# An out-projection chunk with the products of the high half of the weights first

## The edit

In a chunk of `deproject` the order of the 24 products was, for each block of rows and each 128 tokens, high by high, high by low, low by high, behind waits for both halves of the weights. After it the chunk waits for the high half alone, does the 16 products with it, waits for the low half, and does the 8 products with that. The products, their operands and the signal at the end of the chunk stay.

```diff
                         pe.wait_ge(hi_ready, 4 * gp + c + 1)
+                        for k in range(QK):
+                            for t in range(NT):
+                                mm(out(t), x(hi, k, t), w_hi[:, c % 2, k, :], start=(c == 0 and k == 0), stop=False)
+                                mm(out(t), x(lo, k, t), w_hi[:, c % 2, k, :], start=False, stop=False)
                         pe.wait_ge(lo_ready, 4 * gp + c + 1)
                         for k in range(QK):
                             for t in range(NT):
-                                x_hi = hi[:, 4 * c + k, t * P:(t + 1) * P]
-                                x_lo = lo[:, 4 * c + k, t * P:(t + 1) * P]
-                                mm(out(t), x_hi, w_hi[:, c % 2, k, :], start=(c == 0 and k == 0), stop=False)
-                                mm(out(t), x_hi, w_lo[:, c % 2, k, :], start=False, stop=False)
-                                ins = mm(out(t), x_lo, w_hi[:, c % 2, k, :], start=False,
+                                ins = mm(out(t), x(hi, k, t), w_lo[:, c % 2, k, :], start=False,
                                          stop=(c == 3 and k == QK - 1))
                         ins.then_inc(w_used, 1)
```

More of the change, by code:

```diff
@@ L1349, in step @@
                             ready(c)
+                        x = lambda v, k, t: v[:, 4 * c + k, t * P:(t + 1) * P]
                         pe.wait_ge(hi_ready, 4 * gp + c + 1)
+                        for k in range(QK):
+                            for t in range(NT):
+                                mm(out(t), x(hi, k, t), w_hi[:, c % 2, k, :], start=(c == 0 and k == 0), stop=False)
+                                mm(out(t), x(lo, k, t), w_hi[:, c % 2, k, :], start=False, stop=False)
                         pe.wait_ge(lo_ready, 4 * gp + c + 1)
```

## The computation

```python
def _layer_ab(x, ln, w_in, sink, w_out):
    ...
    y = y * jax.nn.silu(z)
    return x + y @ w_out

def _layer_c(x, ln, w_in, rpb, w_out):
    ...
    y = y.reshape(b, s, C_WIDTH) * jax.nn.silu(z)
    return x + y @ w_out

def conv_ffn(h, w_up, conv_w, w_down):
    ...
    return (jax.nn.gelu(gate) * val) @ w_down

def second_block(...):
    ...
        x = x + mixed @ w_out[l]
        x = x + conv_ffn(rmsnorm(x, norm2_w[l]), ffn_up[l], ffn_conv_w[l], ffn_down[l])
    return rmsnorm(x, final_norm_w)
```

## Where the time went without the edit

| | us |
|---|---|
| time, median of 3 runs (2266.54 to 2269.53) | 2268.82 |
| the profiled execution's own time | 2265.74 |
| its span in the profile | 2263.5 |
| TensorE matmul busy | 2189.7 (97%) |
| VectorE busy | 1261.8 (56%) |
| ScalarE busy | 888.2 (39%) |
| mean granted TensorE clock | 0.989 |

### One profiled run, no edit

How to read it: one execution, slowest core, us unless ns; L and a number is a source line. 1 busy time by engine, 2 the same in 40 slices (tenths; PEclk the granted TensorE clock), 3 DMA queues, 4 the chain that set the end, 5 groups by cost and what they waited for, 6 DMA issues and landing times.

```text
span 2263.5 us, 36570 instructions
## 1 busy us (share of the span) xinstructions
PE 2189.7 (97%) x15751; PEld 2070.8 (91%) x15751; DVE 1261.8 (56%) x1265; ACT 888.2 (39%) x850; POOL 206.6 (9%) x242
## 2 busy tenths in 40 slices
PE   6999999999999998999999889999999999999997
PEld 6999998899999997789999878999989999899986
DVE  4555555544555555565588645565445655466554
ACT  4344334443333344453546324434333333333333
POOL 0101100002022110002000420001100011000200
PEclk9999999999999999999999999999999999999999
DMA  6755544555555546554554105555555555555553
GB/s 221 220 176 171 168 163 163 186 173 182 167 168 168 181 156 201 173 181 149 168 168 150 56 9 188 194 186 187 186 188 185 185 187 186 191 182 186 186 187 111
DMA packets 212140, 386.66 MB, mean 171 GB/s; under 512 B 26058, under 2 KB 29595, under 8 KB 211739
## 3 DMA queue, kind: packets, MB, share of 16 engines
q1 hardware_dynamic: 185552, 369.19, 49.6%
q10 hardware_dynamic: 26443, 15.30, 2.4%
HBM read 382.36 MB, written 4.00 MB: 171 GB/s over the span
## 4 chain that ended last, share of the span: by engine, by line
PE 90%; DVE 4%; ACT 3%; ACTq 1%; issue 1%; POOL 0%; DMA 0%; DVEq 0%; POOLq 0%
PE acc L1321 20%; PE acc L1323 20%; PE acc L1329 20%; PE acc L1356 8%; PE acc L1357 8%; PE acc L1358 7%; ACT w_hi L333 2%; DVE w_lo L696 1%; PE aux L1448 1%; ACTq L421 1%; PE aux L1426 1%; PE aux L1610 1%; PE aux L1619 1%; PE aux L1373 1%; PE aux L1437 1%
## 5 line engine op out<-in xcount | busy, mean ns | idle before, releaser
L696 DVE TENSOR_TENSOR w_lo<-raw,w_hi 128x2048 fp32r<-128x2048 f32 x348 | 810.9, 2331 | 795.9 <-ACT w_hi L333 795.2
L333 ACT ACTIVATE w_hi<-raw 128x2048 fp32r<-128x2048 f32 x348 | 666.1, 1915 | 1079.2 <-PE acc L1329 752.5
L1321 PE MATMUL acc<-act_hi,w_hi 128*128 128x256 f32 x2496 | 618.4, 288 | 8.5 <-ACT w_hi L333 8.5
L1323 PE MATMUL acc<-act_lo,w_hi 128*128 128x256 f32 x2496 | 608.9, 284 | 0.0
L1321 PEld LDWEIGHTS acc<-act_hi,w_hi 128*128 128x128 f32 x2496 | 481.5, 193 | 10.7 <-DVE act_lo L783 9.4
L1323 PEld LDWEIGHTS acc<-act_lo,w_hi 128*128 128x128 f32 x2496 | 481.7, 193 | 1.2
L1321 PE MATMUL acc<-ff_hi,w_hi 128*128 128x256 f32 x1536 | 372.9, 283 | 0.6 <-issue 0.6
L1323 PE MATMUL acc<-ff_lo,w_hi 128*128 128x256 f32 x1536 | 372.6, 281 | 0.0
L1329 PE MATMUL acc<-act_hi,w_lo 128*128 128x256 f32 x2496 | 325.8, 283 | 0.0
L1329 PEld LDWEIGHTS acc<-act_hi,w_lo 128*128 128x128 f32 x2496 | 310.8, 192 | 0.2
L1323 PEld LDWEIGHTS acc<-ff_lo,w_hi 128*128 128x128 f32 x1536 | 289.6, 189 | 0.1
(11 more groups left out here) (247 smaller groups left out, 1680.7 us busy)
## 6 DMA issues: line engine op xcount, KB each, us to landing
raw<-in_ffn_up SPq DMA_DIRECT2D x96, 1024.0 KB, 5.2
raw<-in_w_in_c SPq DMA_DIRECT2D x64, 1024.0 KB, 5.6
raw<-in_w_in_ab SPq DMA_DIRECT2D x52, 1024.0 KB, 5.1
raw<-in_ffn_down SPq DMA_DIRECT2D x48, 1024.0 KB, 5.1
raw<-in_w_in SPq DMA_DIRECT2D x40, 1024.0 KB, 5.1
raw<-in_w_out_ab SPq DMA_DIRECT2D x16, 1024.0 KB, 5.1
raw<-in_w_out_c SPq DMA_DIRECT2D x16, 1024.0 KB, 5.0
raw<-in_w_out SPq DMA_DIRECT2D x16, 1024.0 KB, 5.1
```

The lines of the kernel that those rows point to most:

```text
L333: copy = lambda out, in_, **k: nc.scalar.activation(out, in_, ACT.Copy, **k)
L696: tt(w_lo[:, c % 2], raw[:, c], w_hi[:, c % 2].bitcast(F32), ALU.subtract).then_inc(lo_ready, 1)
L1321: mm(out(j), w, hi[:, 4 * c + k, :], start=(c == 0 and k == 0 and j % 2 == 0), stop=False, skip_group_check=True)
L1323: mm(out(j), w, lo[:, 4 * c + k, :], start=False, stop=False, skip_group_check=True)
```

## Measured

About level: a run takes 0.23% less time than it did.

The changed kernel takes 2263.61 us (median of 13 runs, 2261.56 to 2264.73) against 2268.6 us (median of 13, 2264.67 to 2270.35): 5.0 us less, ratio 0.9977 with a 95% interval of 0.9969 to 0.9986. The profiled executions have spans of 2259.3 us after and 2263.5 us before.

What follows compares the result with a forecast made beforehand. TensorE, busy for 97% of the span, was taken to bound the kernel. Earlier starts of 2.43 + 2.44 = 4.9 us took 2268.8 to 2263.9 us; with the clock's effects weighed, the forecast was 2264.2 us, range 2260.5 to 2268.0.

Steps and rivals of the forecast that it cites:

- the steady chunks: Out-projection chunks run back to back: copy 1.92 us and subtraction about 2.3 us finish before the chunk begins; no gain there.
- TensorE waits in two chunks only: Third chunk of the first and of the second out-projection: the wait for the low half costs 18.7 us in all.
- 4.9 us in sum: TensorE starts 2.43 and 2.44 us earlier in the two waiting chunks, all of it on its chain.
- the 16 high products cover the subtraction: In the two waiting chunks, sixteen high products outlast the 2.3 us subtraction, so the wait for the low half is over.
- the rest of the two idle times: Idle times of 3.2 and 10.6 us remaining at the two waits are ScalarE's lateness and stay.
- The feared slower case: Low products change PSUM bank at every step; 3 ns more on each of 2304 products adds 7 us: 2271 us; slower 0.06.
- it might stay up behind the shorter first idle time: Behind the first wait: if the shorter idle time leaves the clock up, 2 to 3 us more come back.
- an earlier start might be partly eaten by a longer slow stretch: Behind the waits: if the slow stretch begins earlier but ends at the same moment, only some 1.3 us of each return.

## Review

### Why the prediction was right

The forecast was 2264.2 us, 4.6 us less than before; measured were 2263.61 us, 5.0 us less. The measured cause is that TensorE starts 2.3 us earlier in each of the two chunks in which it waited for the low half of the weights. With the change kept to one of these chunks the kernel gained 2.35 us, with the change kept to the other 2.1 us; in the 94 others alone it gained nothing that can be told from zero (2267.89 against 2267.78 us, ratio 0.9996 with 0.9986 to 1.0005). Both together gave 5.0 us, ratio 0.9977 (0.9969 to 0.9986).

- That the steady chunks give nothing, since both halves of the weights lie ready before they are wanted: right. From the third out-projection to the end, over 64 chunks, the traces before and after run at a constant distance of 4.16 to 4.18 us, and the new order with both waits still ahead of it took 2268.34 us, ratio 1.0001 (0.9992 to 1.001).
- That TensorE waits in two chunks only and can start there when the high half is done, 2.43 and 2.44 us earlier, 4.9 us in sum: right, to 0.1 us each. It started 0.11 us behind the high half, so 2.3 us earlier both times. The total wait fell by 4.9 us, from 18.7 to 13.8 us, of which 0.2 us come from ScalarE's transfer starts, which were that much shorter in the profiled execution.
- That the 16 high products cover the subtraction: right. The wait that the change adds in the middle of a chunk shows no idle time; in the second of the two chunks the low products began at 905.60 us, some 3.5 us after the half of the subtraction that they need.
- That the rest of the two idle times, said to be 3.2 and 10.6 us, is ScalarE's lateness: right, they measured 3.28 and 10.50 us. In the kernel before, ScalarE's copy began 0.10 us after its last transfer start in both places. With its 16 transfer starts spread over the chunks, the kernel with the old order took 2247.52 us, 20.7 us less, and the wait fell to 1.5 us.
- The feared slower case, 3 ns more for each product because the low ones change the PSUM bank at every step: it did not come. It would have added 7 us; the new order with both waits ahead of it added 0.6 us, with an interval that ends at 2.3 us. One product lasts 389 ns before and after.
- The clock: the prediction named two ways in which it could move the time at these two waits. That it might stay up behind the shorter first idle time was seen in the profiled execution of the changed kernel (0.39 us a product behind 3.28 us of idle time), and not in that of the kernel with the change in the first chunk alone (0.63 us behind 3.27 us). That an earlier start might be partly eaten by a longer slow stretch was seen at the second wait, in a milder form: TensorE started 2.5 us earlier there, and the panel ended 2.0 us earlier. What it left out is that slow stretches far from these waits also differ from one execution to the next: one in the mixer layer took 2.9 us more in the trace after than in the trace before. That the median came so close to the 4.9 us owes something to such effects evening out over 13 runs, which is an inference, since one execution of each kernel was profiled.

How little the clock hangs on the kernel alone is seen at the first wait. Behind the same idle time of 5.6 us, 14 products ran slow (over 0.5 us each) in the kernel before and 8 in the kernel with the change in the second chunk alone, and up to there these two are the same program; in two more kernels with the same wait it was 7 and 7. The Trainium skill, page "TensorE: Matmul & The Clock Gate", section "Part 1: The HAM clock gate (the "warmup" mystery)", says that the monitor behind the clock runs free of the kernel, so that the number of slow products differs from run to run. The traces agree, with 14, 8, 7 and 7. The times show it too: 33 runs of the kernel before took 2264.01 to 2271.67 us, with a mean granted clock of 0.991 in the shortest and 0.987 in the three longest.

The profiled executions of the kernel before and after, in the stretch that holds the first wait (us, TensorE busy, weight loads, VectorE, ScalarE, GpSimd, then the granted clock). Before:

```profile
378.00:390.00 12.00, 7.78 (x22) 6.20 (x23) 4.49 (x2) 3.55 (x2) 0.00 (x0) 0.72 0.55 185
```

After:

```profile
378.00:390.00 12.00, 10.00 (x43) 8.10 (x44) 6.60 (x3) 5.58 (x3) 0.00 (x0) 1.00 0.56 187
```

43 products in the place of 22: at 0.23 us from one to the next the early start gives some 10 of them, and the rest is the granted clock, 1.00 against 0.72. Behind the first wait the trace after gains 2.7 us in this way on top of the early start. That comes from a long slow stretch in the one trace and none in the other. How often the clock stays up behind the shorter idle time, and so what share of the 5.0 us is the clock's, is not shown; the two kernels with half of the change, 2.35 and 2.1 us, leave it little room.

### What to carry to other kernels

A wait moved behind the work that does not need it is worth at most the time between the two signals, apart from what the clock does, and only where the engine really waits there: here 2.3 us at 2 of 96 chunks. Count those places in the list of waits before counting chunks. Then ask what makes the signal late at all: a wait for two signals is put down to the later one alone, and here 18.7 us stood against the subtraction, of which it caused only 4.9 us. The rest led to ScalarE's transfer starts, and taking those out of the way was worth 20.7 us, after which the reordering was worth about 1 us, which four runs do not tell from zero. And compare medians: two single executions of one kernel can differ by several us.

### What the runs showed of the hardware

Some transfer starts in a row cost ScalarE far more than the same starts spread out, and some do not. In the kernel before, three of the eight starts ahead of the third chunk's copy in the second out-projection:

```profile
891.96 3.42 ACTq L500 DMA_DIRECT2D work<-in_lru_wx  x1
895.41 2.70 ACTq L500 DMA_DIRECT2D work<-in_counts  x1
...
898.62 4.09 ACTq L500 DMA_DIRECT2D small<-in_gdn_a_log  x1
```

The same three, one to a chunk:

```profile
904.93 0.37 ACTq L423 DMA_DIRECT2D work<-in_lru_wx  x1
913.87 0.35 ACTq L423 DMA_DIRECT2D work<-in_counts  x1
...
922.67 0.35 ACTq L423 DMA_DIRECT2D small<-in_gdn_a_log  x1
```

In a row these three took 2.7 to 4.1 us each, one to a chunk 0.35 to 0.37 us, and the last of them is a transfer of 3 KB. The other five of the eight took 0.44 to 0.55 us in a row and 0.33 to 0.39 us spread. The eight starts ahead of the first out-projection, 64 KB each, took 0.67 us each in a row and 0.58 to 0.67 us spread: there the row was no dearer, and the gain came from taking 5.35 us of starts out of the copy's way. That a start is held while earlier ones are under way fits the three long ones, but what exactly holds them was not tried.
